# Reordering weight splits, reads and PSUM banks in a one-layer decoder step

## The diff under test

Six reorderings. The splits of the MLP units U_M+6 and U_M+7 move from among the output unit's squares and branches to behind the making of h, on ScalarE and VectorE. VectorE reads keys and values between the low parts of the query weights instead of behind them, and takes the last query after the first pooling split. The attention scores wait for each query by itself. The third and fourth gate units go to PSUM banks 6 and 7, so that the probability transposes wait bank by bank. The last three pairs of hidden tiles are made in one go. For the first four MLP units TensorE takes the two products with h's high part as soon as that is there, and the third when the low part is.

```diff
--- before.py
+++ after.py
@@ -139,7 +139,7 @@
 
 def bank_of(t):
 
-    if U_G <= t < U_G + 2:
+    if U_G <= t < U_G + 4:
         return 4 + t - U_G
     if U_OUT <= t < U_M:
         return (4, 5, 6, 0, 1, 2, 4, 5)[t - U_OUT]
@@ -503,14 +503,15 @@
 
             for j in range(KD):
                 square(U_OUT + j, j)
-                if j + 2 < PAIRS:
+                if j + 4 < PAIRS:
                     high(U_M + j + 2)
             act.wait_ge(sums, 2)
             act.activation(root[:, 0:R], ps[:, 3, 0:R], ACT.Sqrt, bias=eps[:, :], scale=1.0 / D).then_inc(rooted, 1)
             for j in range(KD):
                 act.wait_ge(h_r, j + 1 if j < 2 else j // 2 + 2)
                 act.activation(hn_p[:, 0, j, :], h[:, j, :], ACT.Copy, scale=scaled[:, S_GPRE2 + j:S_GPRE2 + j + 1]).then_inc(hn_hi, 1)
-
+            high(U_M + PAIRS - 2)
+            high(U_M + PAIRS - 1)
 
             root_scale = math.sqrt(A_SCALE * W_SCALE)
             for i in range(FT // 2):
@@ -594,8 +595,15 @@
                 two = slice(2 * i, 2 * i + 2)
                 dve.wait_ge(xo_hi, i + 1)
                 low_part(x_own[:, 1, two, :], xn[:, two, :], x_own[:, 0, two, :]).then_inc(xo_lo, 1)
+            dve.reciprocal(rs[:, 0:C_OWN], root[:, 0:C_OWN]).then_inc(rs_r, 1)
+            dve.wait_ge(rs_r, 2)
+            p = tile_ready(U_K)
+            dve.tensor_tensor(k_t[:, :], p[:, 0:XW], rs[:, :], ALU.mult).then_inc(freed["D"], 1)
             low(U_Q + 1)
+            p = tile_ready(U_V)
+            dve.tensor_tensor(v_t[:, :], p[:, 0:XW], rs[:, :], ALU.mult).then_inc(freed["D"], 1)
             low(U_Q + 2)
+            low(U_Q + 3)
 
             dve.wait_ge(scaled_r, 1)
 
@@ -610,16 +618,10 @@
                 dve.tensor_scalar(q_s[:, i, ::-1], value[:, P:R], bias_col, scale, ALU.add, ALU.mult).then_inc(freed["D"], 1)
 
 
-            dve.reciprocal(rs[:, 0:C_OWN], root[:, 0:C_OWN]).then_inc(rs_r, 1)
-            dve.wait_ge(rs_r, 2)
-            p = tile_ready(U_K)
-            dve.tensor_tensor(k_t[:, :], p[:, 0:XW], rs[:, :], ALU.mult).then_inc(freed["D"], 1)
-            p = tile_ready(U_V)
-            dve.tensor_tensor(v_t[:, :], p[:, 0:XW], rs[:, :], ALU.mult).then_inc(freed["D"], 1)
-            low(U_Q + 3)
-            for i in range(QT):
+            for i in range(QT - 1):
                 query(i)
             low(U_UP)
+            query(QT - 1)
 
             dve.wait_ge(bias_in, 16)
 
@@ -787,7 +789,8 @@
                 h_low(2 * i - 2, 2 * i)
                 new_h(slice(2 * i, 2 * i + 2), i + 2)
             h_low(KD - 2, KD)
-
+            low(U_M + PAIRS - 2)
+            low(U_M + PAIRS - 1)
 
             dve.scalar_tensor_tensor(out=shrink[:, :], in0=shrink[:, :], scalar=EPS, in1=shrink[:, :], op0=ALU.mult, op1=ALU.mult)\
                 .then_inc(eps_r, 1)
@@ -816,9 +819,10 @@
                 low_two(FIRST_TWO + 2 * i)
             late = FT // 2 - HID_LAG
             for n in range(FIRST_TWO + FT, N_UNITS, 2):
-                for i in range(late, min(late + 2, FT // 2)):
+                together = min(2 if late == FT // 2 - HID_LAG else 3, FT // 2 - late)
+                for i in range(late, late + together):
                     hidden_parts(i)
-                late = min(late + 2, FT // 2)
+                late += together
                 if n == U_DN + (H_SUMS + 3) * DN_PARTS:
                     spread_eps()
                 low_two(n)
@@ -933,9 +937,10 @@
                 mm = pe.transpose(ps[0:n, 3, i * KVW:(i + 1) * KVW], v_t[:, c0:c0 + n], ident[:, :])
             mm.then_inc(v_turned, 1)
 
-            pe.wait_ge(freed["D"], order[U_Q + QT - 1])
             for hh in HEAD_ORDER:
                 g, i = hh // GRP, hh % GRP
+                if g == 0:
+                    pe.wait_ge(freed["D"], order[U_Q + i])
                 lane = slice(g * HD, (g + 1) * HD)
                 mm = pe.matmul(ps[:, 4 + hh // 2, (hh % 2) * 2 * WIN:(hh % 2 + 1) * 2 * WIN], q_t[lane, i, :], k_t[lane, 0:2 * P],
                                start=True, stop=True)
@@ -956,12 +961,14 @@
                     own_unit(n, PAST)
 
             pe.wait_ge(shifted, 2)
-            gate_units(0, G_TURN)
-            pe.wait_ge(freed["A"], order[U_G + 1])
+            gate_units(0, 2)
+            pe.wait_ge(shifted, 4)
+            gate_units(2, G_TURN)
 
 
             for b in range(4):
                 pe.wait_ge(normed, b // 2 + 1)
+                pe.wait_ge(freed["A"], order[U_G + b])
                 for i in range(4):
                     hh, c = 2 * b + i // 2, i % 2
                     mm = pe.transpose(ps[:, 4 + b, i * P:(i + 1) * P], prob[:, hh, c * WIN:(c + 1) * WIN], ident[:, :])
@@ -1041,10 +1048,14 @@
                 weights(n)
                 bank_free(n)
             for k in range(KD):
+                pe.wait_ge(hn_hi, k + 1)
+                for n in together:
+                    w_high, w_low = pair(n, k)
+                    pe.matmul(ps[:, bank_of(n), 0:R], w_high, hn_p[:, 0, k, :], start=k == 0, stop=False)
+                    pe.matmul(ps[:, bank_of(n), 0:R], w_low, hn_p[:, 0, k, :], start=False, stop=False)
                 pe.wait_ge(hn_lo, k + 1)
                 for n in together:
-                    mm = product(ps[:, bank_of(n), 0:R], pair(n, k),
-                                 (hn_p[:, 0, k, :], hn_p[:, 1, k, :]), k == 0, k == KD - 1)
+                    mm = pe.matmul(ps[:, bank_of(n), 0:R], pair(n, k)[0], hn_p[:, 1, k, :], start=False, stop=k == KD - 1)
                     if k == KD - 1:
                         mm.then_inc(unit_done, 1)
             for n in range(U_M + M_TOGETHER, U_DN):
```

## The computation

```python
q, k, v, up, ga, gp = project_in(hp, norm_pre_mix[l], w_in[l], b_in[l])
o = window_attention(q, band(k), band(v), valid_p, bias_p, attn_sinks[l])
z = pool_mix(ext, 0, w_pool_grp[l], pool_scale[l])
...
a = attn_o @ w_attn_up
p = pool_z @ w_pool_up
m = jax.nn.sigmoid(ga) * a + jax.nn.sigmoid(gp) * p
h = x + rms_norm(m @ w_out, g_post_mix)
f = jnp.square(jax.nn.relu(rms_norm(h, g_pre_mlp) @ w_mlp_up)) @ w_mlp_down
return h + rms_norm(f, g_post_mlp)
```

## Where the time went without the edit

| | |
|---|---|
| time, median of 3 runs | 208.5 us (208.42 to 209.3) |
| the profiled execution's own time | 208.52 us |
| its span, slowest core (core 2) | 206.1 us |
| spans of the 8 cores | 203.6 to 206.1 us |
| mean granted clock of the cores | 0.972 to 0.988 |
| busy, TensorE / VectorE / ScalarE | 91% / 79% / 66% |
| chain that ended last: TensorE / VectorE / ScalarE / transfers | 40% / 29% / 12% / 12% |
| transfers over the span | 59.55 MB, 289 GB/s |

### Its profile

One profiled execution on the slowest core, in us unless ns is written; L12 is line 12 of the kernel. 1 busy time (PEld: TensorE's weight loads), 2 busy tenths in 40 slices (PEclk: granted clock), 3 DMA queues, 4 the chain that ended last, 5 costly groups with the idle time before them and its releaser, 6 DMA issues.

```text
span 206.1 us, 6115 instructions; the slowest of 8 cores (203.6 to 206.1 us)
## 1 busy us (share of the span) xinstructions
PE 187.6 (91%) x2629; PEld 182.3 (88%) x2629; DVE 162.8 (79%) x244; ACT 135.5 (66%) x211; POOL 25.7 (12%) x25
## 2 busy tenths in 40 slices
PE   8799989989999999991799999999999699999960
PEld 8588869989999999991799999999999699999950
DVE  0388699899967994399762999999999989999224
ACT  2556678999878910575237999999595477865110
POOL 1000000000000003100000000000000399506700
PEclk9999999999999999999679999999999999999995
DMA  5999999999999999999999899999999999990002
GB/s 111 290 320 315 348 320 354 331 346 339 285 314 320 339 333 337 341 340 329 289 306 355 267 264 305 349 311 348 341 328 362 323 269 308 323 359 26 0 3 108
DMA packets 16442, 59.55 MB, mean 289 GB/s; under 512 B 1952, under 2 KB 1952, under 8 KB 16288
## 3 DMA queue, kind: packets, MB, share of 16 engines
q1 hardware_dynamic: 16272, 59.13, 88.2%
q10 hardware_dynamic: 144, 0.04, 0.1%
HBM read 58.27 MB, written 0.89 MB: 287 GB/s over the span
## 4 chain that ended last, share of the span: by engine, by line
PE 40%; DVE 29%; ACT 12%; DMA 12%; issue 5%; DVEq 0%; ACTq 0%
DVE w_lo L563 14%; PE ps L864 10%; PE ps L866 10%; PE ps L865 10%; DMA ring<-in_weights 9%; ACT w_hi L393 7%; DVE w_lo L554 5%; PE ps L911 3%; DMA x<-in_x_t 3%; DVE large L808 2%; DVE large L631 1%; DVE large L810 1%; DVE rs L742 1%; ACT large L443 1%; PE ps L983 1%
## 5 line engine op out<-in xcount | busy, mean ns | idle before, releaser
L393 ACT ACTIVATE w_hi<-ring 128x1024 f16<-128x1024 f32 (+1 forms) x63 | 89.1, 1422 | 29.8 <-issue 11.7
L864 PE MATMUL ps<-x_own,w_hi 128*128 128x136 f16 (+1 forms) x416 | 76.5, 226 | 2.3 <-DVE x_own L766 0.8
L865 PE MATMUL ps<-x_own,w_hi 128*128 128x136 f16 (+1 forms) x416 | 76.4, 226 | 0.0
L866 PE MATMUL ps<-x_own,w_lo 128*128 128x136 f16 (+1 forms) x416 | 76.4, 226 | 0.0
L563 DVE SCALAR_TENSOR_TENSOR w_lo<-ring,w_hi 128x2048 f16<-128x2048 f32 x27 | 66.5, 2478 | 6.7 <-ACT w_hi L393 6.7
L554 DVE SCALAR_TENSOR_TENSOR w_lo<-ring,w_hi 128x1024 f16<-128x1024 f32 x36 | 43.4, 1219 | 9.7 <-ACT w_hi L393 9.6
L864 PEld LDWEIGHTS ps<-x_own,w_hi 128*128 128x128 f16 x416 | 41.3, 99 | 3.6 <-issue 1.8
L864 PE MATMUL ps<-large,w_hi 128*128 128x136 f16 x240 | 42.8, 223 | 1.9 <-DVE large L810 1.9
L865 PE MATMUL ps<-large,w_hi 128*128 128x136 f16 x240 | 42.8, 223 | 0.0
L866 PE MATMUL ps<-large,w_lo 128*128 128x136 f16 x240 | 42.8, 223 | 0.0
L866 PEld LDWEIGHTS ps<-x_own,w_lo 128*128 128x128 f16 x416 | 41.3, 99 | 0.0
(11 more groups left out here) (162 smaller groups left out, 262.0 us busy)
## 6 DMA issues: line engine op xcount, KB each, us to landing
ring<-in_weights SPq DMA_DIRECT2D x106, 512.0 KB, 14.1
x<-in_x_t SPq DMA_DIRECT2D x2, 528.0 KB, 7.2
large<-in_bias SPq DMA_DIRECT2D x1, 1024.0 KB, 16.2
out_y_t<-h SPq DMA_DIRECT2D x2, 272.0 KB, 2.3
board<-in_board SPq DMA_DIRECT2D x1, 516.0 KB, 17.5
out_board<-board SPq DMA_DIRECT2D x1, 324.0 KB, 14.4
vec<-in_vectors ACTq DMA_DIRECT2D x1, 36.0 KB, 6.8
```

The lines of the kernel that those rows point to most:

```text
L393: act.activation(w_hi[:, i % PAIRS:i % PAIRS + count, :], ring[:, n % SLOTS:n % SLOTS + count, :], ACT.Copy, scale=W_SCALE).then_inc(hi_r, ...
L864: pe.matmul(out, wh, ah, start=first, stop=False)
L865: pe.matmul(out, wh, al, start=False, stop=False)
L866: return pe.matmul(out, wl, ah, start=False, stop=last)
```

## Expected

VectorE was taken to bound the path ahead of the MLP, and TensorE to be busy to the end after the last hidden parts. 2.3 + 0.8 + 1.9 = 5.0 us, taken as 4.7, gave 203.8 us, range 201.3 to 206.3.

## Timing with the edit

New time over old: 0.991, so faster.

| | before | after |
|---|---|---|
| median of the same sets of runs | 209.09 us (208.42 to 213.54, 6 runs) | 207.22 us (206.99 to 207.92, 6 runs) |
| ratio, 95% interval | | 0.991 (0.9885 to 0.9935) |
| the profiled execution's own time | 208.52 us | 207.27 us |
| its span, slowest core | 206.1 us (core 2) | 205.2 us (core 3) |
| spans of the 8 cores | 203.6 to 206.1 us | 202.5 to 205.2 us |

The change saves 1.9 us (1.7 without the run of 213.54 us), where 4.7 were forecast. Ratios are of runs in which no die's cores were slowed at a lower granted clock; in the sets of the last two experiments most runs were slowed so, and there a single run of the kernel before (209.11 us) stands beside the others and no ratio is given.

The account below looks back on a forecast made before the run.

Parts of the forecast that it names:

- Two splits moved from ahead of the sums for h to behind h, 2.3 us: Ahead of the MLP: moving the splits of U_M+6 and U_M+7 behind h brings the sums forward by 2.3 us.
- Nothing counted for the earlier reads, the query waits and the gate banks: Before the sums: their 0.7 us wait goes, but the gain ends at the transfer for U_M+5, so nothing is counted.
- The moved splits fit into idle time: First four MLP units: ScalarE and VectorE should have idle time for the moved splits while TensorE works.
- 0.8 us from the clock and from taking the products with h's high part first: First four MLP units, clock averaging 0.76: a shorter stand before them and high parts first return an estimated 0.8 us.
- 1.9 us at the last hidden parts, passed on because TensorE is busy to the end: End of the first MLP product: three tiles together ahead of a double split remove nearly all of TensorE's 1.9 us wait.
- The slower way, transfers running dry: Moved splits release ring slots some 9 us later, the MLP waits for weights: about 211 us; chance of slower 0.05.

Follow-up runs that it names:

- the last two experiments: Kernel before with the two splits moved and last three hidden tiles together: 207.54 us; kernel before with GpSimd's four large steps cut to 8 columns: 209.22 us.

## Afterwards

### Why the prediction was wrong

The forecast was 203.8 us (201.3 to 206.3); 207.2 was measured. The direction was right, the size was less than half. The main cause: the gain at the last hidden parts (the MLP's activations, which the down product needs) was given back behind them, because VectorE's double splits (the low parts of two weight units at once), slowed beside GpSimd, became what TensorE waits for. On the mean of the cores the stretch from the first relu to the last hidden part became 1.75 us shorter and the stretch behind it 2.29 us longer.

- **Two splits moved from ahead of the sums for h to behind h, 2.3 us.** Right. From the first square of the output units to the root of their sums the cores took 12.50 us before and 10.38 after, 2.1 less.
- **Nothing counted for the earlier reads, the query waits and the gate banks.** Borne out, though without an interval: with only the moved splits and the grouped hidden tiles the kernel took 207.54 us, against 207.22 with all six reorderings.
- **The moved splits fit into idle time.** True of VectorE, not of ScalarE: its two conversions (1.99 us from 106.40 us on) end where the first relu starts. On cores whose clock did not disturb the stretch, root to relu took 9.04 us before and 9.40 after, and also 9.40 with the splits alone moved.
- **0.8 us from the clock and from taking the products with h's high part first.** This step failed. The clock was read from one core: core 2 took 10.40 us from root to relu, the other seven 9.03 to 9.05, so there was little to win back; with the conversions in the way the mean rose from 9.21 to 9.41 us. The high parts first are worth some 0.16 us at best: with the splits left in their old place and the rest changed, six cores took 8.87 or 8.88 us. With the splits moved, the stretch is 9.41 us with and without them. The clock still fell to 0.67 in the slowest core around the sums.
- **1.9 us at the last hidden parts, passed on because TensorE is busy to the end.** This step failed most. TensorE was busy there because it had stood: VectorE used the stand to get ahead with the splits. Taking three tiles in one go only moves a double split of 2.29 us from ahead of the last hidden part to behind it, and TensorE needs both. With the other reorderings but without the moved splits this showed bare: 2.21 us gained, 2.28 lost. The splits came late there because of GpSimd: four of them took 4.09, 3.42, 2.85 and 4.58 us in place of 2.29 while GpSimd worked on h. With GpSimd's steps cut down in the kernel after, all took 2.3 us, the last stretch fell from 38.38 to 36.70 us and the time to 206.05 us (ratio to before 0.9855, 0.982 to 0.9891, against 0.991, 0.9885 to 0.9935). The same cut in the kernel before changed nothing (209.22 beside 209.11 us, a single run of each, and a last stretch of 36.09 us in both): there slow splits of the same length lay behind the stand too, but VectorE had one more double split done by then, so TensorE waited for none.
- **The slower way, transfers running dry.** It did not happen: their engines' share was 0.96 to 1.02 from 98 to 113 us, around the sums and the moved splits. But transfers may be the limit that lies next: from 150 to 200 us ScalarE's conversions on core 3 waited 2.1 us for weights before and 13.0 after, and but for the first slice of the span (1/40) the transfer engines' busy share is 0.8 or more up to the last tenth in both kernels. No run tested how much of the forecast they would have allowed.

The two effective parts are not additive, which a sum of waits cannot show. The moved splits alone measured a ratio of 0.9989, all the others without them 0.9984, the whole 0.991. With the splits moved and the last hidden tiles made in twos as before, TensorE comes earlier and stands longer for the last hidden parts, 2.3 to 2.7 us from matmul to matmul on all cores instead of 2.1. Behind such a stand the granted clock fell on seven cores of eight (0.56 over 2.7 us on one of them), and their last stretch was 1.4 to 1.6 us longer than the 36.09 us of the eighth. With three tiles in one go TensorE stands several times for at most 1.6 us each, and the clock stays at 1.00 in the 6 us behind the last hidden part on all cores. So the grouping saved some 1.5 us after all (ratio 0.9981 without it, 0.991 with it), by another way than predicted. That the longer stand brought the clock down is read from these profiles; no run changed the stand alone.

From the first square on, the four stretches (to the root, to the first relu, to the last hidden part, to the last root) add up to -2.12 + 0.20 - 1.75 + 2.29 = -1.4 us in the two profiles; the runs show -1.9. The profiles are one execution each, and the rest of 0.5 us is within what two of them differ by: the kernels before with and without GpSimd's steps have sums of 111.60 and 112.18 us.

### What to carry to other kernels

When a wait of the bounding engine goes, look at what its feeder did during that wait: here the feeder used it to get ahead, became the next wait, and its slowest instructions behind that point said how much of the gain stayed. Moving work of the feeder from ahead of a wait to behind it gains little if the waiter needs that work next (2.21 us won, 2.28 lost). Read the clock, and any price, from all cores and not from the slowest alone.

### What the runs showed of the hardware

A VectorE instruction that reads two SBUF tensors is held up by a GpSimd one at work on SBUF tensors, and the profile books this as its own duration, not as a wait. After the change each slowed split ended 2.1 to 2.2 us after a GpSimd step did: the one at 172.50 us ended at 177.08, and GpSimd's step ended at 170.60 + 4.33 = 174.93; the one at 162.37 ended at 166.46, and GpSimd's at 160.33 + 3.98 = 164.31. So the split was not slowed in proportion but started when GpSimd was done. The Trainium skill, "SBUF — State Buffer", section "SBUF: two separate sides", has this as an exclusive lock: a VectorE instruction with two SBUF inputs against a GpSimd one that reads SBUF, whichever starts first holds the shared ports for the whole instruction. By that rule, the trace agrees: the 2.1 to 2.2 us behind the other's end are about the 2.29 us that a split takes alone.

GpSimd is held up in the same way, in turn with VectorE. Its sum over 128x272 began at 167.73 us and took 2.69 us, but a split was at work until 169.80, and the sum ended 0.6 us behind that. With GpSimd's steps cut to 8 columns, the one that began beside a split took 2.18 us and ended at 162.42, where the split ended at 162.37; one with no split beside it took 0.20 us.

Around the last hidden parts TensorE's granted clock stayed at 1.00 behind every stand of up to 2.10 us (all eight cores before, all eight with GpSimd's steps cut there, four with only the splits moved), and fell on 10 of 12 cores behind stands of 2.30 to 2.66 us; two cores with 2.66 us kept it, so the length of the stand did not decide it alone.
